# Expert rows gathered as separate u and v rows of 4 KB, in two rings, in place of joint rows of 8 KB in one ring

## The diff under test

The two tables are no longer laid side by side. Each step has two gathers of 128 rows of 4 KB, one of u rows and one of v rows, so 2048 gathers in all. The room of seven 8 KB buffers is cut into fourteen of 4 KB: six for u, free again once the dot of the step is done (`dotted`), and eight for v, free again once TensorE has summed the step (`v_done`). POOL issues u, then v, of each step in order. VectorE waits for u alone; TensorE waits for the diagonal and, newly, for v. The four blocks of `w_out` at the start now lie in the eight v buffers, so the first eight v gathers wait for them and the first six u gathers do not.

```diff
--- before.py
+++ after.py
@@ -82,7 +82,7 @@
         return self.stack.enter_context(self.nc.Block())
 
 
-BUFS = 7
+U_BUFS, V_BUFS = 6, 8
 DIAGS = 3
 HALF = T // 2
 SIDE = P // 2
@@ -255,15 +255,16 @@
 
     def __init__(self, nc, s, choice, A, consts, bank, resid, scale, gain_rows, ring, room):
         self.nc, self.choice, self.ones, self.ps, self.resid, self.scale = nc, choice, consts["diagonal"], bank, resid, scale
-        self.uv, self.gain, self.ring = (A["uv0"], A["uv1"]), gain_rows, ring
-        self.bufs = len(ring)
+        self.u, self.v, self.gain = (A["u0"], A["u1"]), (A["v0"], A["v1"]), gain_rows
+        self.u_ring, self.v_ring = ring[:U_BUFS], ring[U_BUFS:]
         self.hid = room.sb("hid", [P, HK])
         self.act_out = room.sb("act_out", [P, HK])
         self.diagonal = room.sb("diagonal", [P, DIAGS, SIDE])
         (self.gain_in, self.x_there, self.dotted, self.gelued, self.placed, self.v_done, self.added, self.weighed) = (s.sem(f"e_{x}") for x in (
              "gain_in", "x_there", "dotted", "gelued", "placed", "v_done", "added", "weighed"))
         self.half_done, self.half_added = s.sem("e_half_done"), s.sem("e_half_added")
-        self.landed = [s.sem(f"landed{k}") for k in range(self.bufs)]
+        self.u_landed = [s.sem(f"u_landed{k}") for k in range(U_BUFS)]
+        self.v_landed = [s.sem(f"v_landed{k}") for k in range(V_BUFS)]
 
     def pool(self, pool, opening):
         nc = self.nc
@@ -274,13 +275,15 @@
                     pool.wait_ge(self.choice.first, 1)
                 elif n == PK or k % (2 * PK) == 0:
                     pool.wait_ge(self.choice.chosen, p * self.choice.PAIRS + k // (2 * PK) + 1)
-                if n >= self.bufs:
-                    pool.wait_ge(self.v_done, n - self.bufs + 1)
-                elif n >= opening.HELD:
+                at = bass.IndirectOffsetOnAxis(self.choice.idi[:, p % 2, k:k + 1], 0)
+                if n >= U_BUFS:
+                    pool.wait_ge(self.dotted, n - U_BUFS + 1)
+                nc.gpsimd.indirect_dma_start(self.u_ring[n % U_BUFS], None, self.u[p // NT], at).then_inc(self.u_landed[n % U_BUFS], 16)
+                if n >= V_BUFS:
+                    pool.wait_ge(self.v_done, n - V_BUFS + 1)
+                else:
                     opening.pool_wait(pool, n)
-                nc.gpsimd.indirect_dma_start(self.ring[n % self.bufs], None, self.uv[p // NT],
-                                             bass.IndirectOffsetOnAxis(self.choice.idi[:, p % 2, k:k + 1], 0)).then_inc(
-                                                 self.landed[n % self.bufs], 16)
+                nc.gpsimd.indirect_dma_start(self.v_ring[n % V_BUFS], None, self.v[p // NT], at).then_inc(self.v_landed[n % V_BUFS], 16)
 
     def row_inputs(self, dve, p):
         c = p % NT
@@ -293,8 +296,8 @@
 
     def dot(self, dve, p, k):
         n = p * HK + k
-        dve.wait_ge(self.landed[n % self.bufs], (n // self.bufs + 1) * 16)
-        row = self.ring[n % self.bufs][:, 0:D].rearrange("p (a d) -> p a d", a=2)
+        dve.wait_ge(self.u_landed[n % U_BUFS], (n // U_BUFS + 1) * 16)
+        row = self.u_ring[n % U_BUFS].rearrange("p (a d) -> p a d", a=2)
         self.nc.vector.tensor_tensor_reduce(out=row, in0=row, in1=self.ps[:, 6:8], scale=1.0, scalar=0.0, op0=ALU.mult, op1=ALU.add,
                                             accum_out=self.hid[:, k:k + 1]).then_inc(self.dotted, 1)
 
@@ -342,11 +345,12 @@
         if k == 0 and p:
             pe.wait_ge(self.added, p)
         pe.wait_ge(self.placed, n + 1)
+        pe.wait_ge(self.v_landed[n % V_BUFS], (n // V_BUFS + 1) * 16)
         for a in range(2):
             for r in range(2):
                 rows = slice(r * SIDE, (r + 1) * SIDE)
                 last = self.nc.tensor.matmul(self.ps[a * SIDE:(a + 1) * SIDE, 4 + r], self.diagonal[rows, n % DIAGS],
-                                             self.ring[n % self.bufs][rows, D + a * T:D + (a + 1) * T], start=k == 0, stop=k == HK - 1)
+                                             self.v_ring[n % V_BUFS][rows, a * T:(a + 1) * T], start=k == 0, stop=k == HK - 1)
             if n == 2 * NT * HK - 1 and a == 0:
                 last.then_inc(self.half_done, 1)
         last.then_inc(self.v_done, 1)
@@ -584,7 +588,6 @@
 
 
     HEADS = 2
-    HELD = 3
     MIXED = ((0, 1), (1, 1), (0, 0), (1, 0))
 
     def __init__(self, nc, s, mix, tail, weights, norms, bank, resid, blocks, rows):
@@ -598,7 +601,7 @@
         sp.dma_start(self.blocks[i], self.tail.out_blocks[i]).then_inc(self.blocks_in, 16)
 
     def pool_wait(self, pool, n):
-        pool.wait_ge(self.out_done, 4 + n - self.HELD + 1)
+        pool.wait_ge(self.out_done, 4 + n // 2 + 1)
 
     def mixed_bank(self, x):
         return self.ps[:, 2 + x % 2].rearrange("p (d t) -> p d t", d=4)
@@ -1491,8 +1494,8 @@
         gain0 = room.sb("gain0", [P, D])
         weights = Weights(nc, s, [wbuf[:, k] for k in range(2)], bank)
         norms = Norms(nc, s, resid, gains, ident, bank)
-        ring = room.sb("ring", [P, BUFS, 2 * D])
-        mix0 = First(nc, s, A, weights, norms, bank, resid, ident, place, own, ring[:, 0].rearrange("p (t d) -> p t d", t=2))
+        ring = room.sb("ring", [P, U_BUFS + V_BUFS, D])
+        mix0 = First(nc, s, A, weights, norms, bank, resid, ident, place, own, ring[:, 0:2])
         keys = place("keys", 12800, [P, 2 * PH * NKEYS])
         tail0 = Tail(nc, s, A, 0, A["w_out0"], (8, 32), weights, norms, bank, resid, scores, keys, place("q0", 4096, [P, 2, 2, HALF]),
                      place("rows0", 0, [P, 2, D]), place("xT_query0", 2048, [P, KD, HALF]), choice)
@@ -1504,11 +1507,11 @@
                      rows1, xT, choice)
         gain_rows = [gain0[:], place("gain1", 11296, [P, D])[:], place("gain2", 14848, [P, D])[:]]
         scale = lambda p: norms.rs[:, p // 2 * 2 + 1, p % 2:p % 2 + 1]
-        experts = Experts(nc, s, choice, A, consts, bank, resid, scale, gain_rows, [ring[:, k] for k in range(BUFS)], room)
+        experts = Experts(nc, s, choice, A, consts, bank, resid, scale, gain_rows, [ring[:, k] for k in range(U_BUFS + V_BUFS)], room)
         mix1 = Recurrent(nc, s, A, weights, norms, tail1, bank, xT, xb, own("gate_x", 0, [P, RT, HALF]), xc, own("i_gate", 2048, [P, RT, HALF]),
                          av, rows1, wr, wi, experts)
         final = Final(nc, s, resid, out, part("f_rows", 0, [P, NT, D]), gain_rows[2], experts)
-        opening = Opening(nc, s, mix0, tail0, weights, norms, bank, resid, [ring[:, Opening.HELD + i] for i in range(4)],
+        opening = Opening(nc, s, mix0, tail0, weights, norms, bank, resid, [ring[:, U_BUFS + 2 * i:U_BUFS + 2 * i + 2].rearrange("p a d -> p (a d)") for i in range(4)],
                           part("first_rows", 2048, [P, 2, D]))
         loaded = [s.sem(f"loaded{k}") for k in range(2)]
         x_in = [s.sem(f"x_in{t}") for t in range(2)]
@@ -2037,8 +2040,10 @@
         "w_c_out": blocks(x["c_w_out"][0], wide),
         "w_query": np.stack([blocks(x["peer_w_query"][k], range(0, 2 * PH * P, BC)) for k in range(2)]),
         "keysT": x["peer_sub_keys"].transpose(0, 4, 1, 2, 3).reshape(2, P, 2 * PH * NKEYS),
-        "uv0": np.concatenate([x["peer_u"][0], x["peer_v"][0]], axis=1),
-        "uv1": np.concatenate([x["peer_u"][1], x["peer_v"][1]], axis=1),
+        "u0": x["peer_u"][0],
+        "u1": x["peer_u"][1],
+        "v0": x["peer_v"][0],
+        "v1": x["peer_v"][1],
         "ffn_rows": x["ffn_norm"],
         "final_norm": x["final_norm"],
     }
```

## What the kernel has to compute

```python
def peer_ffn(h, w_query, sub_keys, u_tab, v_tab):      # M = 512 rows, D = 1024, f32
    ...                                                # ids, g: 8 heads x top 16 = 128 experts a row
    ids = ids.reshape(nblk, PEER_BLOCK, H * K)         # 4 blocks of 128 rows
    g = g.reshape(nblk, PEER_BLOCK, H * K)
    hb = hf.reshape(nblk, PEER_BLOCK, D)

    def block(args):
        xb, idb, gb = args
        u = jnp.take(u_tab, idb, axis=0)               # tables of 16384 x 1024
        v = jnp.take(v_tab, idb, axis=0)
        act = jax.nn.gelu(jnp.einsum('nkd,nd->nk', u, xb).astype(f32)) * gb
        return jnp.einsum('nk,nkd->nd', act.astype(v.dtype), v)

    out = lax.map(block, (hb, ids, g))
    return out.reshape(B, T, D).astype(h.dtype)

def reference(x, ...):
    h = x
    for layer in range(DEPTH):                         # 2 layers
        hn = rms_norm(h, mix_norm[layer])
        ...                                            # layer 0: linear attention + dilated attention; layer 1: RG-LRU
        hn = rms_norm(h, ffn_norm[layer])
        h = h + peer_ffn(hn, peer_w_query[layer], peer_sub_keys[layer], peer_u[layer], peer_v[layer])
    return rms_norm(h, final_norm)
```

## Baseline

| what | before |
|---|---|
| device time, median of 3 runs (lowest) | 2935.57 us (2934.66 us) |
| time of the profiled execution | 2933.7 us |
| its span | 2931.6 us |
| PE / DVE / ACT / POOL busy | 76% / 65% / 43% / 34% |
| DMA in the chain that ended last | 52% of the span |
| gathers (software queue): packets, MB, share of 16 engines | 147456, 1073.81, 87.6% |
| other loads and stores (hardware queue) | 19312, 106.34, 9.0% |
| issue of a gather to its landing, median | 13.4 us |

### Profiler output for the unedited kernel

One profiled execution on the slowest core, in us unless ns is written; L12 is line 12 of the kernel. 1 busy time (PEld: TensorE's weight loads), 2 busy tenths in 40 slices (PEclk: granted clock), 3 DMA queues, 4 the chain that ended last, 5 costly groups with the idle time before them and its releaser, 6 DMA issues.

```text
span 2931.6 us, 36327 instructions
## 1 busy us (share of the span) xinstructions
PE 2237.9 (76%) x12088; PEld 882.1 (30%) x12088; DVE 1909.5 (65%) x5683; ACT 1271.3 (43%) x3746; POOL 986.8 (34%) x1028
## 2 busy tenths in 40 slices
PE   8999887788895877777886766867877666666666
PEld 6764333234341322222331322323332111111110
DVE  1258656876477867576678667577578766567444
ACT  4244543583445446334344437333434333335333
POOL 0023333333333333333333333333333333333332
PEclk9999999889997978889997887989998666666666
DMA  6379999999999999999999999999999999999997
GB/s 231 119 308 426 421 427 426 406 359 422 426 426 424 419 412 423 427 423 425 427 423 412 420 427 413 427 425 427 427 425 410 413 427 426 427 414 426 427 427 335
DMA packets 166955, 1182.46 MB, mean 403 GB/s; under 512 B 19552, under 2 KB 20080, under 8 KB 24176
## 3 DMA queue, kind: packets, MB, share of 16 engines
q0 software_dynamic: 147456, 1073.81, 87.6%
q1 hardware_dynamic: 19312, 106.34, 9.0%
HBM read 1177.98 MB, written 2.10 MB: 403 GB/s over the span
## 4 chain that ended last, share of the span: by engine, by line
DMA 52%; PE 22%; DVE 13%; ACT 8%; issue 5%; POOL 0%; DVEq 0%; SPq 0%; ACTq 0%; POOLq 0%
DMA main_ring<-in_uv,main_idi 51%; PE main_bank L348 12%; DVE main_ring L298 6%; PE main_bank L392 5%; PE main_bank L390 3%; ACT main_diagonal L315 2%; ACT main_act_out L311 1%; ACT L303 1%; ACT main_act_out L303 1%; DVE main_topi L161 1%; DVE main_work L153 1%; DVE main_idf L208 1%; PE main_bank L640 1%; DVE main_topi L155 1%; DVE main_pick L201 0%
## 5 line engine op out<-in xcount | busy, mean ns | idle before, releaser
L348 PE MATMUL main_bank<-main_ring,main_diagonal 64*64 64x512 f32 x8192 | 1365.7, 753 | 621.6 <-ACT main_diagonal L315 579.5
L298 DVE CUSTOM_DVE_ANT_0 main_ring<-main_ring,main_bank 128x1024 f32<-128x1024 f32 x1024 | 1243.4, 1220 | 843.5 <-DMA main_ring<-in_uv,main_idi 834.0
L281 POOL DMA_INDIRECT main_ring<-in_uv,main_idi x1024 | 986.6, 963 | 1920.4 <-PE main_bank L348 1710.8
L303 ACT ACTIVATE main_act_out<-main_hid 128x1 f32<-128x1 f32 x1024 | 206.7, 202 | 1439.4 <-DVE main_hid L298 1438.1
L348 PEld LDWEIGHTS main_bank<-main_ring,main_diagonal 64*64 64x64 f32 x8192 | 253.2, 153 | 1400.8 <-ACT main_diagonal L315 1229.0
L392 PE MATMUL main_bank<-main_xT,main_w_block 128*128 128x256 f32 x1408 | 400.3, 412 | 5.7 <-ACT main_xT L427 5.7
L315 ACT ACTIVATE main_diagonal<-main_ones,main_act_out 128x64 f32<-128x64 f32 x1024 | 356.2, 348 | 40.4 <-PE main_bank L348 7.1
L392 PEld LDWEIGHTS main_bank<-main_xT,main_w_block 128*128 128x128 f32 x1408 | 248.6, 194 | 287.7 <-issue 254.7
L311 ACT ACTIVATE main_act_out<-main_act_out,main_gate 128x1 f32<-128x1 f32 x1024 | 301.5, 294 | 33.2
L392 PE MATMUL main_bank<-main_xT_query,main_w_block 128*128 128x256 f32 x448 | 116.3, 395 | 0.5 <-DMA main_w_block<-in_w_query 0.5
L390 PE MATMUL main_bank<-main_w_block,main_xT 128*128 128x256 f32 x384 | 101.2, 400 | 0.0
(11 more groups left out here) (214 smaller groups left out, 1340.2 us busy)
## 6 DMA issues: line engine op xcount, KB each, us to landing
main_w_block<-in_w_query SPq DMA_DIRECT2D x32, 1024.0 KB, 9.2
main_w_block<-in_w_ab SPq DMA_DIRECT2D x24, 1024.0 KB, 8.7
main_ring<-in_uv,main_idi POOLq DMA_INDIRECT x1024, 13.4
main_w_block<-in_w_c_in SPq DMA_DIRECT2D x16, 1024.0 KB, 9.4
main_w_block<-in_w_c_out SPq DMA_DIRECT2D x8, 1024.0 KB, 9.2
main_att_bias<-in_att_bias SPq DMA_DIRECT2D x16, 256.0 KB, 5.2
main_ring<-in_w_out SPq DMA_DIRECT2D x4, 1024.0 KB, 4.9
main_w_block<-in_w_out SPq DMA_DIRECT2D x4, 1024.0 KB, 9.6
```

The source lines that it names most:

```text
L281: nc.gpsimd.indirect_dma_start(self.ring[n % self.bufs], None, self.uv[p // NT], bass.IndirectOffsetOnAxis(self.choice.idi[:, p % 2, k:k + ...
L298: self.nc.vector.tensor_tensor_reduce(out=row, in0=row, in1=self.ps[:, 6:8], scale=1.0, scalar=0.0, op0=ALU.mult, op1=ALU.add, accum_out=s ...
L303: self.nc.scalar.activation(self.act_out[:, k:k + 1], self.hid[:, k:k + 1], ACT.Gelu_apprx_tanh).then_inc(self.gelued, 1)
L348: last = self.nc.tensor.matmul(self.ps[a * SIDE:(a + 1) * SIDE, 4 + r], self.diagonal[rows, n % DIAGS], self.ring[n % self.bufs][rows, D + ...
```

## On the chip

Slower: a run takes 1.2% more time than it did.

The changed kernel takes 2968.78 us (median of 4 runs, 2968.66 to 2969.68) against 2935.11 us (lowest 2931.37) for the kernel before in the same measurement: a ratio of 1.0118, 95% interval 1.0103 to 1.0133, or 34 us more. One of the 4 runs of the kernel before took 6266.32 us, the other three 2931.37 to 2935.57 us, and the ratio is taken from these three. The page of the kernel after answers the rows of before as follows: the rate in 40 slices, the packets of the gathers, and the groups of the dot and of the two gathers (busy us, mean ns | idle us before, what ended it).

The account below looks back on a forecast made before the run. The prediction took the DMA engines to bound the kernel from about 170 us on, with POOL becoming as slow or slightly slower. It summed 2935 + 35 (POOL) + 25 (packets) + 5 (start) = 3000 us, range 2945 to 3065 us.

Parts of the forecast that it names:

- The limit: From about 170 us on, DMA engines bound the kernel; filling slices below 427 GB/s is worth 20 to 40 us at most.
- The term for POOL: Where gathers run alone, two gathers a step take POOL 2.48 to 2.53 us against 2.46 us: about 35 us more.
- the other stretches: Stretches POOL does not already bound, as where weight blocks share the engines and a step's pace is above 2.6 us.
- The term for the packets: Twice as many packets of half the size cost perhaps 1 to 2%, about 25 us where POOL does not already bound.
- its best case: 4 KB packets cost nothing extra, POOL hides behind weight traffic, separately freed rings refill dips between passes: about 2945 us.
- The start: At the kernel's start, the first v gathers wait for the blocks of `w_out`: about 5 us lost.
- The chances: For the whole kernel: faster by over 2% 0.04, within 2% 0.41, slower by over 2% 0.55.

## Looking back

### Why the prediction was right about the direction and too high by 31 us

**What costs the time: the smaller packets, shown.** With rows of 8 KB the DMA engines moved 426 to 427 GB/s wherever they were full, with rows of 4 KB 419 to 420 GB/s. A step of 1.05 MB takes 2.46 us at 427 GB/s and 2.50 us at 420, and over the 128 steps of a pass that is 5 us. The passes that wait for the engines took 4 to 6 us longer each, and the whole kernel 34 us (2968.78 against 2935.11 us). Two runs tell this from the other suspects. POOL, which now has two gathers to issue for each step, is the first: with the v rows loaded through ScalarE's queue, still as 4 KB rows, POOL did half the work and the time was 2973.6 us, no better than the 2968.78 us of the changed kernel. The second transfer in each step is the other: with those v rows cut further, into 2 KB pieces, and no more transfers, the best slices fell again, to 414 and 415 GB/s, and 2 KB pieces alone moved at 407 GB/s. The cost that this gives for each extra packet, about 5 ns on its engine, makes the whole step from 427 to 420 GB/s and leaves next to nothing for the second transfer.

**The limit was named rightly.** The prediction said that the DMA engines bound the kernel from 170 us on, so that more or earlier freed buffers could only fill dips of the rate. With the buffers cut seven and seven and both freed by the sum, the kernel took 2971.05 us: in total the changed order of freeing is worth nothing that these runs resolve.

**The term for POOL was the step that failed.** The prediction had 35 us for two gathers a step on POOL (2.48 to 2.53 us, against a transfer of 2.46 us) and added 25 us for the packets in the other stretches. The 35 us were charged to 60% of the stream of 2760 us, wherever gathers run alone. POOL's pace was read well: gathers followed each other at 1.24 us from start to start. But beside the slower transfers, which themselves need 2.50 us a step, it costs next to nothing: relieving POOL gave no time back. Alone it would have cost about 14 us and not 35: the kernel with joint rows, its POOL held at 2.50 us a step, took 2948.79 us (ratio 1.005). Of that, 10 us arose in the last two passes, 636 us or 23% of the stream, where hardly any weight blocks load and a step took 2.48 and 2.49 us before. In the five passes ahead of them, with 2.63 to 2.84 us a step on average, POOL's pace cost 1.2 us together. So the average over a whole pass decided, and not the stretches inside it in which gathers run alone; that the ring of seven buffers and the longer steps let POOL catch up fits this, and was not tested by itself.

**The term for the packets was sized well as a rate, and spread too thinly.** The guess of 1 to 2% came from one window of half a microsecond at 418 GB/s; 427 to 420 is 1.7%. In so short a window one packet of 4 KB more or less is 8 GB/s, so that it came out near was luck. The 25 us also do not follow from the guess: 1 to 2% of the 1100 us to which it was applied are 11 to 22 us. The cost acts in all stretches bound by the DMA, where the prediction charged it only to those in which it thought POOL had time to spare. Over the 2760 us of the stream 1.7% would be 46 us, and 34 were measured. Part of the difference is shown: pass 1 took 362.9 us before and 362.4 us after. Between 570 and 670 us the kernel before moved only 331 to 378 GB/s, so the DMA engines were not the limit there. Slack is not the whole reason, though: with seven and seven buffers, both freed by the sum, and the same 4 KB packets, pass 1 took 367.0 us, at 391 GB/s from 550 to 750 us where the changed kernel had 400 and the kernel before 393. So the new rings seem to have made up for the packets in this pass, by filling dips, which the prediction had named for its best case. Single traces of a pass also differ otherwise: with joint rows and POOL held at 2.29 us a step, pass 1 took 360.1 us, so the size of this gain, 4 to 5 us, is rough.

**The start.** The prediction had 5 us for the first v gathers, which wait for blocks of the output weights. The trace shows none of these waits on POOL: the gathers run on at 1.24 us. Between 160 and 190 us the kernel moved 1.6 MB less than before, 3.8 us of transfer, and 2.1 us of that is a later first gather in code that did not change. Some 2 us are left, whose cause no run separates.

**The chances.** With 55% on slower by over 2%, the prediction favoured a result that did not come, since it summed two costs that hide behind each other. The forecast of 3000 us had the rest of the range, 2945 to 3065 us, around it, and the result lies inside.

### What to carry to other kernels

Where the DMA engines are full, count packets and not only bytes: cutting 8 KB rows into 4 KB rows cost 1.7% of the rate, and neither of the two ways of cutting and freeing the buffers that were measured gave it back in total. When two stages come out at nearly the same pace, their costs must not be added: price each alone and take the larger, and then test by relieving one of them. A stage slightly slower than the limit cost here only in those passes whose average step left it no slack. And where two queues compete with packets of different size, expect the one with the smaller packets to fall behind.

### What the runs showed of the hardware

An extra data packet costs a small, nearly constant time on its DMA engine. A step's 1.05 MB are eight rows of 8 KB on each of 16 engines. Eight data packets more for a step (and one small completion packet) took it from 2.46 us at 427 GB/s to 2.50 us at 420 GB/s, about 5 ns for each. With 2 KB pieces alone, 407 GB/s, the same bytes take 2.58 us: sixteen data packets more than at 4 KB and no more completion packets, again 5 ns for each. Whether this time goes by in the engine or in the memory that it reads is not shown.

Two queues that were both full shared the DMA engines by packets and not by bytes. In 20 us, gathers of 4 KB rows moved 1495 packets and 5.46 MB, and loads of 2 KB pieces beside them 1492 packets and 2.86 MB. With 4 KB on both sides each queue moved 1148 packets and 4.18 MB in 20 us.

A plain load of 4 KB rows through ScalarE's queue and a gather by POOL reached, side by side, the same rate as gathers alone, 419 to 420 GB/s. The rows of the plain load lay at a fixed distance of 127 rows and those of the gather where the chosen experts lie, so the place of the rows did not matter here.

The DMA share of a window did not show which limit held: it was 1.01 at 426 GB/s, and with 8 KB rows and POOL held at 2.50 us a step it stood at 1.01 also at 420 GB/s:

```profile
2640.00:2920.00 280.00, 189.72 (x884) 31.39 (x888) 160.80 (x349) 109.64 (x352) 207.53 (x1140) 0.64 1.01 420
```

The rate in GB/s beside the size of the packets told more.
